# Modulation blocks of shift and scale together, projection segments accumulated by pairs of row blocks, and four early pairs of expert slots

**Trace summary.** How to read it: one execution, slowest core, us unless ns; L and a number is a source line. 1 busy time by engine, 2 the same in 40 slices (tenths; PEclk the granted TensorE clock), 3 DMA queues, 4 the chain that set the end, 5 groups by cost and what they waited for, 6 DMA issues and landing times.

```text
span 1778.5 us, 18819 instructions
## 1 busy us (share of the span) xinstructions
PE 1697.8 (95%) x7152; PEld 800.8 (45%) x7152; DVE 648.1 (36%) x1375; ACT 289.9 (16%) x735; POOL 118.6 (7%) x161
## 2 busy tenths in 40 slices
PE   7999999999999998898999999999999998988988
PEld 3466566654434332242345565666553432323322
DVE  1257555566122120121124566565661211201211
ACT  2234222012101010000022432221030100000100
POOL 0251000000000000000012500000000000000000
PEclk9999999999999999999999999999999999999999
DMA  9531233765999999999983223238559999999997
GB/s 396 186 116 48 107 119 119 279 236 198 411 429 428 428 428 429 428 428 428 426 348 139 101 82 115 105 116 330 224 212 413 428 428 429 429 428 428 429 428 327
DMA packets 49250, 533.81 MB, mean 300 GB/s; under 512 B 5856, under 2 KB 7040, under 8 KB 10528
## 3 DMA queue, kind: packets, MB, share of 16 engines
q1 hardware_dynamic: 45360, 522.74, 71.3%
q0 software_dynamic: 2112, 7.97, 1.3%
q10 hardware_dynamic: 1712, 2.20, 0.4%
HBM read 530.76 MB, written 2.13 MB: 300 GB/s over the span
## 4 chain that ended last, share of the span: by engine, by line
PE 74%; DMA 22%; DVE 2%; issue 1%; ACT 1%; SPq 0%; POOL 0%; DVEq 0%
PE bank L2081 21%; DMA ring<-in_w_moe 21%; PE bank L1682 12%; PE bank L1701 7%; PE bank L1748 6%; PE bank L2118 5%; PE bank L1930 5%; PE bank L1784 2%; DMA ring<-in_w_mix 2%; PE bank L1844 2%; PE bank L1997 1%; PE bank L1710 1%; PE bank L1819 1%; PE bank L1673 1%; PE bank L1670 1%; PE bank L1868 1%
## 5 line engine op out<-in xcount | busy, mean ns | idle before, releaser
L1682 PE MATMUL bank<-hT,ring 128*128 128x384 f32 x768 | 258.2, 489 | 0.0
L2081 PE MATMUL bank<-M,hT 128*64 128x512 f32 x992 | 221.4, 595 | 16.6 <-DMA M<-in_w_moe 16.1
L2081 PE MATMUL bank<-ring,hT 128*64 128x512 f32 x1024 | 227.1, 594 | 9.9 <-DMA ring<-in_w_moe 9.9
L1682 PEld LDWEIGHTS bank<-hT,ring 128*128 128x128 f32 x768 | 143.6, 190 | 102.5 <-issue 6.7
L2081 PEld LDWEIGHTS bank<-ring,hT 128*64 128x64 f32 x1024 | 72.5, 137 | 156.0 <-issue 139.8
L2081 PEld LDWEIGHTS bank<-M,hT 128*64 128x64 f32 x992 | 69.9, 137 | 158.1 <-issue 133.9
L1701 PE MATMUL bank<-M,ring 128*128 128x384 f32 x384 | 136.1, 498 | 0.7 <-ACT M L792 0.7
L2081 PE MATMUL bank<-ring,M 128*64 128x512 f32 x512 | 115.4, 596 | 15.5 <-DMA ring<-in_w_moe 14.2
L2081 PE MATMUL bank<-M 128*64 128x512 f32 x512 | 115.9, 595 | 14.4 <-DMA M<-in_w_moe 14.4
L1748 PE MATMUL bank<-ring,hT 128*128 128x512 f32 (+1 forms) x288 | 117.6, 568 | 0.5 <-DVE hT L1113 0.3
L989 ACT ACTIVATE hT<-bank 128x512 f32<-128x512 f32 x32 | 19.1, 598 | 571.9 <-PE bank L2081 571.9
(11 more groups left out here) (243 smaller groups left out, 1537.8 us busy)
## 6 DMA issues: line engine op xcount, KB each, us to landing
ring<-in_w_moe SPq DMA_DIRECT2D x96, 2048.0 KB, 30.7
M<-in_w_moe SPq DMA_DIRECT2D x94, 2048.0 KB, 30.4
ring<-in_w_mix SPq DMA_DIRECT2D x110, 1024.0 KB, 5.2
arena<-in_w_moe SPq DMA_DIRECT2D x2, 2048.0 KB, 14.7
ring<-in_w_mix SPq DMA_DIRECT2D x4, 576.0 KB, 5.0
arena<-in_bias_rows POOLq DMA_DIRECT2D x4, 512.0 KB, 6.5
g2slot<-in_bias_rows POOLq DMA_DIRECT2D x4, 512.0 KB, 7.3
M<-in_counts POOLq DMA_DIRECT2D x2, 768.0 KB, 8.1
```

The source lines that it names most:

```text
L1682: ins = mm(ps[:, 0:TOK], w[:, q, (j % 4) * P:(j % 4 + 1) * P], hT[:, 4 * h + q, :], start=(h == 0 and q == 0), stop=(h == 1 and q == 3))
L2081: ins = mm(bank[b][64 * e:64 * e + 64, :], lhs(e, 4 * h + q), w[:, q, :], start=(h == 0 and q == 0), stop=(h == 1 and q == 3))
```

**Starting point.**

- time of the profiled execution: 1780.58 us
- its span in the profile: 1778.5 us
- TensorE busy (PE, matmul): 1697.8 us (95%)
- VectorE busy (DVE): 648.1 us (36%)
- ScalarE busy (ACT): 289.9 us (16%)
- weights and data moved: 533.81 MB, mean 300 GB/s
- granted TensorE clock: 0.998 of full speed
- chain that ended last: PE 74%, DMA 22%, DVE 2%, issue 1%, ACT 1%
- 500 to 700 us (experts, layer 0): PE busy 188.99 of 200, DMA share 1.01, 428 GB/s
- 340 to 400 us (gates, layer 0): PE busy 60.00 of 60, DMA share 0.60, 236 GB/s

**Task.**

```python
mod = silu(c) @ w_mod[l] + b_mod[l]                  # one row per stream, 6 * 1024 wide
sh1, sc1, g1, sh2, sc2, g2 = jnp.split(mod, N_MOD, axis=-1)
h = rmsnorm(x, lp['norm1_g']) * (1 + sc1) + sh1
y, new = token_mixing(h, lp, ctx)                    # z = h @ w_in, then pooling, two attentions, gates
x = x + g1 * y
h = rmsnorm(x, lp['norm2_g']) * (1 + sc2) + sh2
x = x + g2 * ec_moe(h, ...)                          # 16 experts, each 3 matrices of 1024 x 1024
```

**Modification.** The modulation units are packed anew: block q now holds 256 shift values and the 256 scale values that go with them, so that one block serves two row blocks. The front then goes in four rounds, q = 0 to 3: modulation block, columns, transposes of row blocks 2q and 2q+1, scaling on the way out of PSUM, and the matmuls of segments 0 and 1 with those two row blocks. The raw copy and the scaling in place are gone. In rounds 1 to 3 the modulation block and row block 2q use PSUM bank 6, the columns and row block 2q+1 bank 7. In layer 1 the row copy of block 0 goes from VectorE (after the first tile's normalisation) to ScalarE ahead of the statistics of x. Several buffers move, so that slot 14 is free at the end of attention and is loaded there with slots 8, 10 and 12.

```diff
-EARLY = (8, 10, 12)
-DOUBLES = EARLY + (0, 4, 2, 6) + (14,)
+EARLY = (8, 10, 12, 14)
+DOUBLES = EARLY + (0, 4, 2, 6)
...
+    use(("mod", 0), 0)
+    use(("modcol", 0), 3)
+    for q in range(NQ):
+        if q:
+            use(("mod", q), 6)
+            use(("modcol", q), 7)
+        for k in range(2):
+            use(("h1", 2 * q + k), 6 + k)
...
-ISSUE = [1, 2, 3, 4, 5, 6, 0, 7, 9, 10, 11, 8] + list(range(12, NU - 4)) + [NU - 1, NU - 2, NU - 4, NU - 3]
+ISSUE = [1, 2, 5, 3, 4, 7, 6, 0, 9, 10, 11, 8] + list(range(12, NU - 4)) + [NU - 1, NU - 2, NU - 4, NU - 3]
...
-        g1b = view(12288, 2, D)
-        junk = view(14336, D)
+        g1b = arena[:, 2048:4096].rearrange("p (v d) -> p v d", d=D)
+        junk = view(18304, D)
...
-                    elif s >= RING:
-                        sp.wait_ge(x_mixed, 3 * (l + 1))
-                        sp.wait_ge(xss_ready, 6 * (l + 1))
...
+                if l > 0:
+                    mod_row(l, 0)
                 x_stats(l, 0)
                 if l == 0:
                     mod_row(l, 0)
-                    for kb in BACK[1::2]:
-                        h_raw(l, kb)
...
+                for q in range(NQ):
+                    if q:
+                        mod_row(l, q)
+                    h_evac(l, q)
...
                 normalise(0)
-                if l > 0:
-                    mod_row(l, 0)
...
+                for q in range(NQ):
+                    mod_cols(l, 0, q, 2 * q, 2 * q + 2, q + 1)
+                    h_evac(l, q)
...
                 if l == 0:
                     mod(l, 0)
-                    norm_turn(l, "h1", 0, BACK)
-                mod(l, 2)
-                begin(l, ("modcol", 0))
-                mod_cols(l, 0, 0, 0, False)
-                mod_cols(l, 0, 2, 1, True)
-                norm_turn(l, "h1", 0, FRONT)
+                    norm_turn(l, 0)
+                    mod_cols(l, 0)
+                else:
+                    mod_cols(l, 0)
+                    norm_turn(l, 0)
                 segment(0, 0, range(T))
-                if l > 0:
-                    norm_turn(l, "h1", 0, BACK)
-                mod(l, 1)
-                mod(l, 3)
-                segment(1, 0, (0,))
-                begin(l, ("modcol", 2))
-                mod_cols(l, 2, 1, 0, False)
-                mod_cols(l, 2, 3, 1, True)
-                segment(1, 0, (1, 2))
-                segment(0, 1, range(T))
-                segment(1, 1, range(T))
-                for h in range(2):
-                    segment(2, h, range(T))
+                for q in range(1, NQ):
+                    mod(l, q)
+                    segment(1, q - 1, (0, 1))
+                    mod_cols(l, q)
+                    norm_turn(l, q)
+                    segment(1, q - 1, (2,))
+                    segment(0, q, range(T))
+                segment(1, NQ - 1, range(T))
+                for q in range(NQ):
+                    segment(2, q, range(T))
```

More of the change, by code:

```diff
@@ L104, in count_table @@
     return out.reshape(1, 4 * TOK)
-FRONT, BACK = tuple(range(KB // 2)), tuple(range(KB // 2, KB))
-MODROW = {0: 0, 2: 1, 1: 0, 3: 1}
+NQ = KB // 2
 TILES = (1, 2, 0)
@@ L120, in use @@
         uses.append((name, bank))
[L121 to L131, removed]
+    use(("mod", 0), 0)
[6 more added lines that the diff above has]
+            use(("h1", 2 * q + k), 6 + k)
+        if q == 0:
+            for j in range(2):
+                for t in range(T):
+                    use(("seg", j, t), 3 * j + t)
     for t in range(T):
@@ L209, in plan_units @@
     units = []
-    units += [("mod", 1, 1), ("mod", 0, 0), ("mod", 0, 1), ("mod", 2, 0), ("mod", 2, 1), ("seg", 0, 0), ("mod", 1, 0),
-              ("mod", 3, 0), ("seg", 1, 1), ("mod", 3, 1), ("seg", 1, 0), ("seg", 0, 1)]
+    units += [("mod", 2, 1), ("mod", 0, 0), ("mod", 0, 1), ("mod", 1, 0), ("mod", 1, 1), ("seg", 0, 0), ("mod", 2, 0),
+              ("seg", 1, 0), ("seg", 1, 1), ("seg", 0, 1), ("mod", 3, 0), ("mod", 3, 1)]
     for s in (2, 3):
@@ L280, in hybrid_step @@
         arena = sb("arena", [P, 2 * UNIT])
-        kT = arena[:, 1024:1536]
+        kT = arena[:, 2048:2560]
         cols = sb("cols", [P, L, NCOL])
-        rows = arena[:, 1536:1536 + NROW]
+        rows = arena[:, 2560:2560 + NROW]
         const = sb("const", [P, NCONST])
@@ L289, in hybrid_step @@
         g2slot = sb("g2slot", [P, D])
-        wrout = arena[:, 3016:3272].rearrange("p (a b) -> p a b", b=32)
-        kr = arena[:, 3272:3400].rearrange("p (a b) -> p a b", b=ROPE)
-        krg = arena[:, 3400:3528].rearrange("p (a b) -> p a b", b=ROPE)
+        wrout = arena[:, 1536:1792].rearrange("p (a b) -> p a b", b=32)
+        kr = arena[:, 3528:3656].rearrange("p (a b) -> p a b", b=ROPE)
+        krg = arena[:, 3656:3784].rearrange("p (a b) -> p a b", b=ROPE)
         sskr = sb("sskr", [P, 4])
@@ L299, in hybrid_step @@
         rcon = sb("rcon", [P, 2, NE])
-        wrA = arena[:, 2504:3016].rearrange("p (s a b) -> p s a b", a=KB, b=32)
+        wrA = arena[:, 1024:1536].rearrange("p (s a b) -> p s a b", a=KB, b=32)
         negsink = sb("negsink", [P, SH])
@@ L344, in hybrid_step @@
         wsh = view(17536, 2, KB, NE)
-        g1b = view(12288, 2, D)
-        junk = view(14336, D)
-        wtmp = view(15360, 2, 512)
+        g1b = arena[:, 2048:4096].rearrange("p (v d) -> p v d", d=D)
+        junk = view(18304, D)
+        wtmp = view(16384, 2, 512)
         more_ring = view(0, RINGX - RING, UNIT)
@@ L357, in hybrid_step @@
         osb = view(18944, D)
[L358 to L361, removed]
+        rpart = view(19456, 2, P)
+        work = view(17152, TOK)
+        selm = view(17536, TOK)
+        incl = view(17920, TOK)
         aff = view(19968, T, NE)
@@ L416, in hybrid_step @@
         cols_ready = sem("cols_ready")
-        back_ready = sem("back_ready")
         sq_ready = sem("sq_ready")
@@ L508, in row_of @@
         def row_of(i):
-            return modrow[:, MODROW[i], :]
+            return modrow[:, i % 2, :]
         def part_sum(i, s):
@@ L645, in _ @@
                 if l == 0:
-                    pool.wait_ge(landed[slot_of(UNITS[5])], 16)
+                    pool.wait_ge(*unit_landing(l, ("seg", 1, 0)))
                 pool.dma_start(rows[:, :], a["rows"][l].partition_broadcast(P)).then_inc(rows_in, 16)
@@ L749, in mod_row, with h_evac @@
                 read(l, ("mod", i), F(row_of(i), ps[:, :], ACT.Copy))
[L751 to L762, removed]
-                ps = wait_full(act, l, ("h1", kb))
[L764 to L771, removed]
+            def h_evac(l, q):
+                act.wait_ge(cols_ready, NQ * l + q + 1)
+                kb = 2 * q + 1
+                ps = wait_full(act, l, ("h1", kb))
+                F(hT[:, kb, 0:P], ps[:, 0:P], ACT.Identity, scale=amp[0][:, kb, 0:1], bias=shift[0][:, kb, 0:1])\
+                    .then_inc(front_act, 1)
+                act.wait_ge(front_act, NQ * l + q + 1)
+                read(l, ("h1", kb), F(hT[:, kb, P:TOK], ps[:, P:TOK], ACT.Identity, scale=amp[0][:, kb, 1:2],
+                                      bias=shift[0][:, kb, 1:2]))
             def exps(l, m, j):
@@ L797, in _ @@
                     mod_row(l, 0)
-                    for kb in BACK[1::2]:
-                        h_raw(l, kb)
-                mod_row(l, 2)
-                act.wait_ge(cols_ready, 2 * l + 1)
-                h_front(l)
-                if l > 0:
[L804 to L810, removed]
+                for q in range(NQ):
+                    if q:
+                        mod_row(l, q)
+                    h_evac(l, q)
                 for t in range(T):
@@ L1076, in normalise @@
                 V.tensor_scalar(xn[:, t, :], x[:, t, :], rstd[:, t:t + 1], None, ALU.mult).then_inc(xn_ready, 1)
-            def mod_row(l, i):
-                ps = wait_full(dve, l, ("mod", i))
-                read(l, ("mod", i), V.tensor_copy(row_of(i), ps[:, :]))
             def mod_cols(l, k, name, lo, hi, count):
@@ L1097, in mod_cols, with h_evac @@
                 V.tensor_tensor(amp[k][:, lo:hi, :], amp[k][:, lo:hi, :], col(g0), ALU.mult).then_inc(cols_ready, 1)
-                dve.wait_ge(cols_ready, 2 * l + count)
-            def h_raw(l, kb):
+                dve.wait_ge(cols_ready, NQ * l + count)
+            def h_evac(l, q):
+                kb = 2 * q
                 ps = wait_full(dve, l, ("h1", kb))
[L1102 to L1119, removed]
+                V.tensor_scalar(hT[:, kb, 0:P], ps[:, 0:P], amp[0][:, kb, 0:1], shift[0][:, kb, 0:1], ALU.mult, ALU.add)\
+                    .then_inc(front_dve, 1)
+                dve.wait_ge(front_dve, NQ * l + q + 1)
+                read(l, ("h1", kb), V.tensor_scalar(hT[:, kb, P:TOK], ps[:, P:TOK], amp[0][:, kb, 1:2], shift[0][:, kb, 1:2],
+                                                    ALU.mult, ALU.add))
             def merge(l, b, j):
@@ L1636, in mod, with mod_cols, norm_turn @@
                         done(l, ("mod", i), ins)
```

(62 more changed lines are left out.)

**After the run.** New time over old: 1.0057, so slower.

The kernel after takes 1791.88 us (median of six runs, 1787.06 to 1793.39), the kernel before, timed beside it, 1780.59 us: a ratio of 1.0057 over all runs, 95% interval 1.0045 to 1.0069 (the two medians alone give 1.0063). By the medians the change makes the kernel 11.3 us slower.

What follows compares the result with a forecast made beforehand. In the fronts TensorE's own order was taken to set the time, with the expert stage DMA-bound. +2.9 us in layer 0 and +1.0 us in layer 1 gave 1784.5 us, range 1779.5 to 1788.5.

Steps and rivals of the forecast that it cites:

- Removing the raw copies and the scaling in place gives almost nothing in layer 0: Layer 0 front: this work lies on VectorE and ScalarE, off the path; TensorE idles only 0.34 us before the first segment.
- The path from the columns to the first segment stands bare: Layer 0 front: this 1.7 us path, covered by 1.51 us of transposes before, loses that cover: +1.4 us.
- TensorE waits in rounds 1 to 3 for the bank that VectorE reads, 0.5 us a round: Both fronts: TensorE waits for two of three small operations before the odd row block: +1.5 us in each layer.
- +2.9 us in layer 0: Layer 0 front: +1.4 us for the bared path and +1.5 us for the bank waits of rounds 1 to 3.
- The early fourth pair gives nothing: Expert stage: loading earlier only lengthens the queue's wait (442.62 to 455.16 us); the DMA-bound stage starts from the same event.
- Layer 1 comes to +1.0 us: Layer 1 front: -2.7 and -1.2 us of gains against +1.8, +1.6 and the new waits.
- forecast -2.7: Layer 1 front: first columns (2.02 us) and half the transposes leave the way to the first segment, about -2.7 us.
- forecast +1.8: Layer 1 front: one modulation block (half of 3.64 us) loses its free place under the statistics, +1.8 us.
- forecast 1.6 + 1.5 - 1.2 = +1.9: Layer 1, us: four columns matmuls and six transposes behind the first segment +1.6; bank waits +1.5; raw-copy wait gone -1.2.

**Why the prediction was wrong.**

The prediction said 1784.5 us, 3.9 us more than before; measured were 1791.88 us, 11.3 us more. The direction was right and the waits stand where it put them, but the price of a wait was wrong. The main cause of the 11.3 us is the new order of the front: it leaves TensorE without work at points where the old order had some, the granted clock falls to its lower level behind that idle time, and one modulation block lands on the path. In the traced execution the slower first matmuls (7.08 and 7.14 us where the full rate gives 5.3) made up about 3.5 us of the 9.5 us by which it was longer, more than any other term. With only the early pair and the moved buffers, the kernel took 1780.24 us, as before. With the idle time of layer 0 filled, one modulation block of layer 1 put back under the statistics of x, and the transposes reordered, all else of the change kept, it took 1782.72 us (ratio 1.0008, interval 0.9998 to 1.0018).

Point by point:

- **"Removing the raw copies and the scaling in place gives almost nothing in layer 0": consistent.** In the kernel before TensorE had been idle for only 0.51 us between 14.7 us and segment 3, so there was next to nothing to win.
- **"The path from the columns to the first segment stands bare": right in place, and counted for its idle time only.** The idle time went from 0.34 to 1.26 us, +0.9 against +1.4 forecast. Left out was that the clock does not survive it. The next six matmuls took 7.08 us instead of 5.3. With ten unused transposes in that place they took 5.39 us. This is the step that failed: idle time was priced as itself. In the kernel before, with the transposes put ahead of the columns and nothing else changed, 0.96 us of additional idling made segment 3 start 2.7 us later; the median rose by 3.3 us (ratio 1.0019, interval 1.0007 to 1.0031).
- **"TensorE waits in rounds 1 to 3 for the bank that VectorE reads, 0.5 us a round": right in place, 0.35 us in size.** With all transposes of the even row block put first it vanished; 0.22 us a round was the gain.
- **"+2.9 us in layer 0": it was +4.4, and made otherwise.** From 14.7 us to segment 3 TensorE was idle for 2.51 us instead of 0.51, so the idle time grew by 2.0 us, less than the 2.9 us forecast. It was busy for 2.4 us longer with the same matmuls, for which the forecast had nothing; 1.8 us of this are the first six matmuls, and the cause of the remaining 0.6 us is open. How early the clock falls differs: in three of the five traced executions with the new order the columns before the first segment already ran at half rate (1.71 us for eight records instead of 0.95), in none of the three with the old order.
- **"The early fourth pair gives nothing": right.** With it and the moved buffers alone the ratio was 0.9997 (0.9988 to 1.0007); the wait of the load queue stayed 12.55 us, and the DMA share at 450 to 455 us fell to 0.21 where it had been 0.99.
- **"Layer 1 comes to +1.0 us": too small, it was +3.9.** The terms: before the first segment -2.2 us (forecast -2.7 by columns and transposes that leave the way), the modulation block +1.85 (forecast +1.8), columns, transposes and waits behind the first segment together +2.15 (forecast 1.6 + 1.5 - 1.2 = +1.9). The missing term was again the clock: the first six matmuls took 7.14 us, 1.9 us over the full rate, where the twelve of before had lost 0.2, so +1.7 us. In two other traced executions, which leave these matmuls and the idle time ahead of them as they are, they took 8.07 and 8.19 us. The cause of the rest, 0.4 us, is open. With that block put back under the statistics of x this front took 4.0 us less, more than twice the block's own 1.85 us: the first matmuls then ran at the full rate (ten in 8.82 us).
- **Not foreseen: the attention stage, +1.5 us in the profiled execution.** A wait of 0.67 us that stands in both kernels was followed by a longer stretch at the lower level. The same wait was followed by a loss of 3.2 us in layer 0 of this execution and of none in its layer 1, and by 1.7 us in layer 0 of the kernel before, so the difference can't be put down to the change.

In the profiled execution the sum is 4.4 + 1.5 + 3.9 = 9.8 us less 0.3 behind it, which is the 9.5 us of the spans. The profiled execution (1790.31 us) was 1.6 us shorter than the median of its kernel; what that difference holds is open. Of the separate repairs, the filled idle time gave 2.5 us, the reordered transposes 1.9 and the block under the statistics 7.1 us by their medians. Their sum, 11.5 us, is more than the 9.2 us of the three together: with four to seven runs that spread over 3.7 to 5.6 us these single values are rough. The pieces of the traces (1.7, 1.3 and 4.0 us, 7.0 in all) are firmer for the fronts, but each is of one execution.

**What to carry to other kernels.**

A pipeline of smaller rounds has more hand-overs between engines, and each needs its own cover: before an order is cut finer, write beside each wait of the bound engine which work stands in it, and keep that work there. Price a new idle time of TensorE at the start of a dense stretch by more than itself: here 0.96 us more of idling cost 2.7 us, and filling such a gap with work that nobody reads gave 1.7 us back although the gap itself stayed. Before more is prefetched, look in the trace for a wait of the load queue further on: here it was 12.54 us, and the extra load only turned into idle DMA time.

**What the runs showed of the hardware.**

The same wait of TensorE in the attention stage (0.66 or 0.67 us, near 194 to 200 us) was followed by different clocks in executions with the same instructions in this stage. The timelines of TensorE there, first of the kernel after, then of the run with the early pair alone:

```profile
198.70 2.25 PE L1811 MATMUL bank<-const,arena 128*128 128x1 f32 x16 [0.67 <-DVEq L1315]
200.81 5.47 PE L1650 MATMUL bank<-M,ring 128*128 128x384 f32 x8
...
207.27 5.33 PE L1631 MATMUL bank<-hT,ring 128*128 128x384 f32 x16
```

```profile
194.58 1.92 PE L1865 MATMUL bank<-const,arena 128*128 128x1 f32 x16 [0.67 <-DVEq L1361]
196.36 2.83 PE L1698 MATMUL bank<-M,ring 128*128 128x384 f32 x8
...
199.90 5.43 PE L1679 MATMUL bank<-hT,ring 128*128 128x384 f32 x16
```

5.47 and 2.83 us for the same eight records; the kernel before and the run with reordered transposes had 4.52 us. From the columns to the next gate matmuls it is 8.57 us (198.70 to 207.27) and 5.32 us (194.58 to 199.90), and 7.00 us in the kernel before: by the execution, the wait was followed by a loss of 3.2, 1.7 or 0 us. Of the eight traced executions, each of another kernel, one lost 3.2 us here, three 1.7 us and four nothing; at the same place in layer 1 two lost about 1.7 us and six nothing. A loss of this size is as large as much of the spread of the kernel after, 1787.06 to 1793.39 us, though only one of its executions has a trace. What decides between the three was not found.

The clock column can miss a fall: in the run with reordered transposes it says 1.00 while eight records of columns take 1.71 us, against 0.95 us in the kernel after, and six segment matmuls take 8.09 us instead of 5.3. A comparison of the durations of like instructions shows the fall. And in the front of layer 0 the fall came in some executions one step earlier than in others, already at the columns (1.71 us instead of 0.95), so filling a single idle time helped in one traced execution (5.39 us for the first six matmuls) and hardly in another (7.16 us, with all three repairs).
